# A one-layer decoder trunk: the recurrence's products on crossed quarters of the array, its operands brought back by transfers, a split gate product, and a third token list made by comparison

## The diff under test

Gate product: up-weights and gate activations are split into high and low float32r parts once, and og is made by four one-pass products in place of two float32 ones. The remaining 32 rows are held three times on 96 partitions, as high, low and high, so that one product does their three terms; for this, unit 2 is made 96 wide by copies.

Recurrence: for pairs 4 to 7 (g = 1) the rows and columns of the small products are crossed, so that the four products of one n lie on four quarters of the array; loops go n outside, g inside. b, k and v are stored to DRAM by pair in the first stage, read back by 24 transfers into the crossed layout, and each chunk is turned by 4 transposes of 128 partitions. The q and y banks alternate with the u banks from chunk to chunk. The wait for all stores moves from the end of the first stage to the engines of the second that need it. The units' vector work is spread over the solve by an estimate of its work, and chunk 0 takes 1.5 filler units into its midst.

Experts: expert 2's list is made like expert 1's, and its gather goes out before the lists are scattered.

```diff
+                for i in range(3):
+                    sp.dma_start(up_g[1][32 * i:32 * i + 32, :], w_gate_up[0, 128:160, :]).then_inc(up_in, 16)
...
+                def store_rows(j):
+                    for done, arr, scr in ((v2_ok, rkv[:, 16 + j, :], v_scr), (kh_ok, rkv[:, 8 + j, :], k_scr), (bh_ok, aa[:, j, :], b_scr)):
+                        sp.wait_ge(done, j + 1)
+                        sp.dma_start(scr[:, j, :], arr).then_inc(rows_out, 16)
...
-                    nc.tensor.matmul(bank[5][:, :], up_g[:, 0, cs], lora[:, 1, :], start=True, stop=False)
-                    nc.tensor.matmul(bank[5][:, :], up_g[0:32, 1, cs], lora[0:32, 2, :], start=False, stop=True).then_inc(og_mm, 1)
+                    if j == 0:
+                        pe.wait_ge(up_ok, 2)
+                        pe.wait_ge(gate_ok, 2)
+                    nc.tensor.matmul(bank[5][:, :], up_hi[:, cs], g_hi[:, :], start=True, stop=False)
+                    nc.tensor.matmul(bank[5][:, :], up_hi[:, cs], g_lo[:, :], start=False, stop=False)
+                    nc.tensor.matmul(bank[5][:, :], up_lo[:, cs], g_hi[:, :], start=False, stop=False)
+                    nc.tensor.matmul(bank[5][:, :], up_rest[0:96, cs], g_rest[0:96, :], start=False, stop=True).then_inc(og_mm, 1)
...
+            def row_bank(c):
+                return 2 * (c % 2)
+            def crossed(h, g):
+                return slice(HD * (h ^ g), HD * (h ^ g) + HD)
+            def first_rows(h, g):
+                return slice(HD * (h ^ g) + C * g, HD * (h ^ g) + C * g + C)
+            def second_rows(h, g):
+                return slice(HD * (h ^ g) + C * (1 - g), HD * (h ^ g) + C * (1 - g) + C)
...
+                pairs_stored(pool)
                 nc.gpsimd.memset(state[:, :, :], 0.0).then_inc(clear, 1)
+                pool.wait_ge(m_in, 16)
+                for half in range(2):
+                    for h in range(2):
+                        src = slice(HD * h + C * half, HD * h + C * half + C)
+                        for g in range(2):
+                            js = slice(HP * g, HP * g + HP)
+                            nc.gpsimd.dma_start(turn_bk[half][first_rows(h, g), js, :], b_scr[src, js, :]).then_inc(rows_in, 16)
+                            nc.gpsimd.dma_start(turn_bk[half][second_rows(h, g), js, :], k_scr[src, js, :]).then_inc(rows_in, 16)
+                            nc.gpsimd.dma_start(turn_v[half][second_rows(h, g), js, :], v_scr[src, js, :]).then_inc(rows_in, 16)
...
-                    for h in range(2):
-                        for half in range(2):
-                            src = slice(HD * h + C * half, HD * h + C * half + C)
-                            to = slice(C * half, C * half + C)
-                            for kind, arr in ((0, bh), (1, kh)):
-                                rs = slice(HD * h + C * kind, HD * h + C * kind + C)
-                                nc.vector.transpose(lbx[c % 2][rs, :, to], arr[src, :, cs]).then_inc(turned, 1)
-                            nc.vector.transpose(uv[c % 2][HD * h + C:HD * h + 2 * C, :, to],
-                                                v[src, :, cs]).then_inc(turned, 1)
-                turn_chunk(0)
+                    for half in range(2):
+                        to = slice(C * half, C * half + C)
+                        nc.vector.transpose(lbx[c % 2][:, :, to], turn_bk[half][:, :, cs]).then_inc(turned, 1)
+                        nc.vector.transpose(uv[c % 2][:, :, to], turn_v[half][:, :, cs]).then_inc(turned, 1)
...
-                    if posted < BEFORE - 1 and 10 * (posted - DONE + 1) <= 3 * n:
+                    work += 2 * (STEP + 2 * left * later)
+                    if posted < BEFORE - 1 and work >= TILE * (posted - DONE):
+                        work += 2200
                         post(posted)
...
+                turn_chunk(0)
...
-                    for g in range(2):
-                        pe.wait_ge(q_ok, 2 * c + g + 1)
-                        if c >= 1:
-                            pe.wait_ge(u_ok, 4 * (c - 1) + 2 * g + 2)
-                        for n in range(HP):
+                    pe.wait_ge(tt_in[x], 64 * (c // 2 + 1))
+                    pe.wait_ge(q_ok, 2 * c + 2)
+                    if c >= 1:
+                        pe.wait_ge(y_ok, 8 * (c - 1) + 8)
+                    for n in range(HP):
+                        for g in range(2):
                             j = HP * g + n
                             for h in range(2):
-                                us = slice(HD * h, HD * h + C)
-                                last = nc.tensor.matmul(bank[2 + g][us, HD * n:HD * n + HD], ttx[x][us, j, :], qs[us, j, :], start=True, stop=True)
-                        last.then_inc(u_mm, 1)
+                                us = first_rows(h, g)
+                                last = nc.tensor.matmul(bank[2 - row_bank(c) + g][us, HD * n:HD * n + HD], ttx[x][us, j, :], qs[us, j, :], start=True, stop=True)
+                            if n == HP - 1:
+                                last.then_inc(u_mm, 1)
...
+                nc.gpsimd.indirect_dma_start(xg[0][:, :], None, hn_scr, bass.IndirectOffsetOnAxis(ap=toks_first[:, 1:2], axis=0)).then_inc(xg_in[0], 16)
                 pool.wait_ge(S["zeroed"], 16)
...
-                pe.wait_ge(S["picks_ok"], 2 * TT)
-                for i in range(TT):
-                    last = nc.tensor.matmul(FIRST[:, 0:1], picks[1][:, i, :], token_f[:, i:i + 1], start=(i == 0), stop=(i == TT - 1))
+                pe.wait_ge(S["picks_ok"], 3 * TT)
+                for e in range(1, 3):
+                    for i in range(TT):
+                        last = nc.tensor.matmul(FIRST[:, e - 1:e], picks[e][:, i, :], token_f[:, i:i + 1], start=(i == 0), stop=(i == TT - 1))
```

More of the change, by code:

```diff
@@ L158, in col @@
             return pcol[:, bass.ds(at + j, n)]
+        b_scr, k_scr, v_scr = (dram(n, [P, PAIRS, T]) for n in ("b_scr", "k_scr", "v_scr"))
         KVN, RAWS, RING = 16, 5, 4
         LORA, K_U, R_U, V_U, FILL = 0, 3, 4, 5, 27
-        UNITS = [(w_in, 3 * D, P), (w_in, 3 * D + P, P), (w_in, 3 * D + 2 * P, 32)]
+        UNITS = [(w_in, 3 * D, P), (w_in, 3 * D + P, P), (w_in, 3 * D + 2 * P, 3 * 32)]
         for j in range(PAIRS):
@@ L214, in high @@
                 act.wait_ge(used, u - RING + 1)
+            if u == 2:
+                for i in range(2):
+                    nc.scalar.activation(w_hi[:, u % RING, :, 32 * i:32 * i + 32], raw[:, n % RAWS, :, 0:32], ACT.Copy)
+                nc.scalar.activation(w_hi[:, u % RING, :, 64:96], raw[:, n % RAWS, :, 0:32], ACT.Copy).then_inc(split_hi, 1)
+                return
             nc.scalar.activation(w_hi[:, u % RING, :, 0:wide], raw[:, n % RAWS, :, 0:wide], ACT.Copy).then_inc(split_hi, 1)
@@ L219, in low @@
             eng.wait_ge(split_hi, u + 1)
+            if u == 2:
+                for i in range(2):
+                    ops.tensor_tensor(w_lo[:, u % RING, :, 32 * i:32 * i + 32], raw[:, n % RAWS, :, 0:32],
+                                      w_hi[:, u % RING, :, 32 * i:32 * i + 32].bitcast(F32), ALU.subtract)
+                ops.tensor_tensor(w_lo[:, u % RING, :, 64:96], raw[:, n % RAWS, :, 0:32], w_hi[:, u % RING, :, 64:96].bitcast(F32),
+                                  ALU.subtract).then_inc(split_lo, 1)
+                return
             ops.tensor_tensor(w_lo[:, u % RING, :, 0:wide], raw[:, n % RAWS, :, 0:wide], w_hi[:, u % RING, :, 0:wide].bitcast(F32),
@@ L251, in build_trunk @@
             up_da = a.sb("up_da", [P, D])
-            up_g = a.sb("up_g", [P, 2, D])
+            g_hi = a.sb("g_hi", [P, T], F32R)
+            g_lo = a.sb("g_lo", [P, T], F32R)
+            g_rest = a.sb("g_rest", [P, T], F32R)
+            up_hi = a.sb("up_hi", [P, D], F32R)
+            up_lo = a.sb("up_lo", [P, D], F32R)
+            up_rest = a.sb("up_rest", [P, D], F32R)
             not_first = a.sb("not_first", [P, T])
-            causal = a.sb("causal", [P, 2, C])
-            ssq, w_log, bonus, og, decay, r_t = (a.sb(n, [P, T]) for n in ("ssq", "w_log", "bonus", "og", "decay", "r_t"))
+            causal = a.sb("causal", [P, 3, C])
+            og, r_t = rkv[:, 4, :], rkv[:, 5, :]
+            ssq, w_log, bonus, decay = (a.sb(n, [P, T]) for n in ("ssq", "w_log", "bonus", "decay"))
             lb = a.sb("lb", [P, NCH, 2, C])
@@ L258, in build_trunk @@
             sc = [a.sb(f"sc{u}", [P, NCH, 2, C]) for u in range(2)]
+            up_g = [sc[u][:, :, :, :].rearrange("p c a t -> p (c a t)") for u in range(2)]
             squares += [lq[u][:, :, :, :].rearrange("p c a t -> p (c a t)") for u in range(2)]
@@ L350, in _ @@
                 load_raw(sp, KVN + 36)
+                store_rows(PAIRS - 1)
                 store_scores(PAIRS - 1)
                 load_raw(sp, KVN + 37)
[L353 to L358, removed]
             @block.tensor
@@ L362, in _ @@
                 pe.wait_ge(consts, 1)
-                pe.wait_ge(prow_in, 16 * (len(rows) + 1))
```

(101 more changed lines are left out.)

96 lines of the change are left out of this document (60 added, 36 removed).

## The program it belongs to

```python
p = rms_norm(x, norm_mix) @ w_in                      # r, k, v, decay, aaa, gate (160 wide), conv, gates
og = sigmoid(gd) @ w_gate_up                          # (512 x 160) @ (160 x 1024)
def step(S, inp):                                     # 16 heads x 64, 512 tokens
    r_t, w_t, k_t, v_t, a_t, b_t = inp
    sa = einsum('bhvk,bhk->bhv', S, a_t)
    S = S * w_t + sa[..., None] * b_t + v_t[..., None] * k_t
    y = einsum('bhvk,bhk->bhv', S, r_t)
...
for e in range(16):                                   # experts: 128 slots each, tokens gathered by list
    he = silu(n @ wg[e]) * (n @ wu[e])
    out = out + combine[:, e:e + 1] * (he @ wd[e])
```

## Where the time went without the edit

| | |
|---|---|
| time, median of 3 | 1279.54 us |
| profiled execution, time / span | 1288.5 / 1286.6 us |
| TensorE products busy | 1197.7 us, 93% |
| VectorE / ScalarE busy | 831.8 us, 65% / 602.8 us, 47% |
| mean granted TensorE clock | 0.968 |
| DMA read / written | 207.54 / 35.17 MB |
| recurrence, first to last chunk | 366.8 to about 620 us |

### Profiler output for the unedited kernel

How to read it: one execution, slowest core, us unless ns; L and a number is a source line. 1 busy time by engine, 2 the same in 40 slices (tenths; PEclk the granted TensorE clock), 3 DMA queues, 4 the chain that set the end, 5 groups by cost and what they waited for, 6 DMA issues and landing times. The chain is left out here.

```text
span 1286.6 us, 19503 instructions
## 1 busy us (share of the span) xinstructions
PE 1197.7 (93%) x7908; PEld 950.9 (74%) x7908; DVE 831.8 (65%) x1312; ACT 602.8 (47%) x893; POOL 58.1 (5%) x99
## 2 busy tenths in 40 slices
PE   7999999998789999989899999989876999999993
PEld 6977767777578888777577887757765887888872
DVE  2035765657857886768576543342455899998986
ACT  4146666642122222222453233143454888888872
POOL 1000000000010000000000000000020000000011
PEclk9999999999899999999899999999987999999996
DMA  9473544554443335443654442310099999999965
GB/s 282 137 230 107 151 136 123 156 158 117 118 138 82 102 103 136 135 136 96 241 184 149 130 149 67 111 53 17 1 296 329 396 397 399 394 399 397 402 240 191
DMA packets 234456, 244.00 MB, mean 190 GB/s; under 512 B 51139, under 2 KB 176221, under 8 KB 233085
## 3 DMA queue, kind: packets, MB, share of 16 engines
q1 hardware_dynamic: 229492, 228.53, 54.1%
q0 software_dynamic: 4736, 14.16, 3.1%
q10 hardware_dynamic: 137, 0.04, 0.0%
HBM read 207.54 MB, written 35.17 MB: 189 GB/s over the span
## 5 line engine op out<-in xcount | busy, mean ns | idle before, releaser
L225 PE MATMUL bank<-xn_hi,w_hi 128*128 128x512 f32 (+1 forms) x664 | 282.0, 425 | 12.1 <-DVE conv_y L870 8.6
L227 PE MATMUL bank<-xn_hi,w_lo 128*128 128x512 f32 (+1 forms) x664 | 263.0, 396 | 0.0
L226 PE MATMUL bank<-xn_lo,w_hi 128*128 128x512 f32 (+1 forms) x664 | 261.5, 394 | 0.0
L220 DVE TENSOR_TENSOR w_lo<-raw,w_hi 128x1024 fp32r<-128x1024 f32 (+1 forms) x107 | 130.3, 1217 | 178.1 <-ACT w_hi L215 177.3
L215 ACT ACTIVATE w_hi<-raw 128x1024 fp32r<-128x1024 f32 (+1 forms) x107 | 111.7, 1046 | 109.9 <-PE bank L227 109.6
L225 PEld LDWEIGHTS bank<-xn_hi,w_hi 128*128 128x128 f32 (+1 forms) x664 | 125.3, 189 | 50.1 <-issue 11.8
L226 PEld LDWEIGHTS bank<-xn_lo,w_hi 128*128 128x128 f32 (+1 forms) x664 | 125.5, 189 | 32.0 <-issue 6.9
L227 PEld LDWEIGHTS bank<-xn_hi,w_lo 128*128 128x128 f32 (+1 forms) x664 | 125.4, 189 | 29.6
L1062 DVE TENSOR_TENSOR xn_lo<-piece,xn_hi 128x1024 fp32r<-128x1024 f32 x76 | 89.2, 1217 | 2.8 <-ACT xn_hi L1057 2.1
L1057 ACT ACTIVATE xn_hi<-piece 128x1024 fp32r<-128x1024 f32 x76 | 77.8, 1059 | 18.3 <-PE bank L1662 16.1
L1660 PE MATMUL bank<-xn_hi,x_hi 128*128 128x512 f32 x188 | 76.9, 409 | 3.1 <-DVE xn_lo L1062 3.1
(11 more groups left out here) (348 smaller groups left out, 2060.6 us busy)
## 6 DMA issues: line engine op xcount, KB each, us to landing
raw<-in_w_in SPq DMA_DIRECT2D x66, 512.0 KB, 4.2
piece<-in_w_e_up SPq DMA_DIRECT2D x11, 2048.0 KB, 13.4
piece<-in_w_e_gate SPq DMA_DIRECT2D x9, 2048.0 KB, 14.9
piece<-in_w_e_down SPq DMA_DIRECT2D x9, 2048.0 KB, 14.4
rkv<-in_w_e_gate SPq DMA_DIRECT2D x7, 2048.0 KB, 14.5
rkv<-in_w_e_down SPq DMA_DIRECT2D x7, 2048.0 KB, 14.3
rkv<-in_w_e_up SPq DMA_DIRECT2D x5, 2048.0 KB, 13.5
raw<-in_wkv_mem SPq DMA_DIRECT2D x16, 512.0 KB, 4.2
```

The costliest lines, as they stand in the source:

```text
L220: ops.tensor_tensor(w_lo[:, u % RING, :, 0:wide], raw[:, n % RAWS, :, 0:wide], w_hi[:, u % RING, :, 0:wide].bitcast(F32), ALU.subtract).th ...
L225: nc.tensor.matmul(out[0:wide, :], w_hi[:, n, k, 0:wide], hi[:, k, :], start=first, stop=False)
L226: nc.tensor.matmul(out[0:wide, :], w_hi[:, n, k, 0:wide], lo[:, k, :], start=False, stop=False)
L227: return nc.tensor.matmul(out[0:wide, :], w_lo[:, n, k, 0:wide], hi[:, k, :], start=False, stop=end)
```

## A guess before measuring

The prediction took TensorE to bound the kernel almost everywhere the change acts. Gains of 8 + 25 + 4 + 10 + 13 = 60 us, 5 kept back, gave 1224 us, 1204 to 1245 in eight of ten cases.

## On the chip

The kernel needs nearly the same time, 0.4% less.

The changed kernel takes 1276.49 us (median of 8 runs, 1272.46 to 1280.34), the kernel before 1281.49 us on the same chips (median of 8). The ratio is 0.996, 95% interval 0.9944 to 0.9976: 5 us faster, where 55 us were forecast.

The account below looks back on a forecast made before the run.

Parts of the forecast that it names:

- Gate product, said to bring 8 us: First stage: four one-pass products replace two float32 ones, eight times; 9 us saved less about 1 us for longer split chain.
- Recurrence, said to bring 25 us: Recurrence's small products on TensorE: crossed quarters run four at a time, 16 to 37 us over 16 chunks, 25 taken.
- 4 by VectorE's fewer transposes: Recurrence: VectorE gives up eight of twelve transposes a chunk, which should also shorten the last chunks, 4 us.
- left open whether products on the same 64 rows gain: Recurrence: three of five groups share 64 rows and gain only if different output columns suffice; 1.0 to 2.3 us a chunk.
- The new order of posts and the waits moved off the stage's end take most of it ...: 10 us: Ahead of the recurrence: most of TensorE's waits, 8.6 us for conv_y and 3.5 at stage start, go; solve arrives last.
- the way to end slower: Read-back starves weight loads of eleven units (32 us), small products do not overlap, experts meet weight stream: 1300 us; slower 0.04.
- Experts, said to bring 13 us: Experts: 11.0 us wait for third token list and about 3 us low clock go; extra picks and products cost 1.
- this rival, the experts meeting the weight stream: Experts: they meet the weight stream instead of the token list; part of the 1300 us slow case, slower given 0.04.
- the 5 us that the forecast kept back: Whole kernel: 5 us held back from the summed 60 us gain for new waits.

## Afterwards

### Why it became 5 us and not 55

The main cause: the change makes the recurrence 26.3 us shorter, but the stretch ahead of it (from the second stage's start to the first chunk of the recurrence, chunk 0) 21.8 us longer, 95.0 us against 73.2. Most of that is its read-back of b, k and v, 6.29 MB sent in one burst of 24 transfers. With the same transfers sent one by one as the convolution units go on, and nothing else changed, the stretch took 79.0 us and the kernel 1262.64 us in place of 1276.49. During the burst a 512 KB load of weights took 28.8 us to land (4.1 us before the change) and the 256 KB store of a convolution result 26.8 us (4.3 us before); TensorE waited 22.7 us. The 5.8 us that pacing leaves are about the size of a new wait at chunk 0, 6.3 us there and 6.9 us in the burst kernel: the change turns that chunk's b, k and v behind the solve, where the kernel before turned them ahead of it. No run moved this step.

Point by point:

- Gate product, said to bring 8 us. Right in kind, 2 us short: a group takes 1.13 us in place of 2.10, 7.8 us over eight, less a wait of 1.7 us for the split operands of the first pair of heads; the first stage ends 5.8 us earlier.
- Recurrence, said to bring 25 us by packing the small products and 4 by VectorE's fewer transposes. Nearly right in sum, 26.3 us, but not in its parts. It was left open whether products on the same 64 rows gain when their output columns differ. They do: a group takes 0.62 us in place of 1.08. Four of the five groups gained 0.46 us and the fifth 0.18, over 16 chunks about 32 us, less about 5 us of waits that TensorE has more in this stretch (17.6 us against 12.8). With only the loop order turned back, so that two quarters of the array work at a time and not four, a group took 0.90 us and the recurrence 10.5 us more; whether the quarters or the banks that alternate bring this was not told apart. That VectorE's relief shortens the recurrence by itself is not shown: TensorE waited only 2.5 us for VectorE in the recurrence before the change. The relief keeps VectorE from holding the shorter chunks: with 24 narrow transposes a chunk in place of four wide ones, the recurrence took 20 us more and VectorE was 84.5% busy in place of 66.9%.
- "The new order of posts and the waits moved off the stage's end take most of it ...: 10 us", where posts are the vector work that follows a convolution unit. This is the step that failed, by 32 us: forecast 10 us shorter, measured 21.8 longer. The wait at the stage's start stayed at 3.3 us (3.5 before). The new order of the vector work brought nothing that shows: with the round trip of b, k and v left out altogether, the solve ended 71.0 us behind the stage's start, against 68.7 before the change. What held the solve was not named: ScalarE's wait for the store of conv_y, 36.4 us in the kernel before, a row of its waits that was not weighed. With the read-back paced and nothing else, this wait was 39.6 us and chunk 0 began at 367.2 us against 366.8 before the change. With that store sent two units earlier as well, the wait was gone, chunk 0 began at 357.3 and the kernel took 1253.01 us. And the burst's cost was put at nothing in the sum. It stood only in the way to end slower, there at 32 us, about 3 us for each of eleven units; what the burst and the moved turn did together was 21.8.
- Experts, said to bring 13 us: mis-sized by about 10. The wait of 11.0 us did go, but at most 3 us came of it: with the third list made the old way the kernel took 1279.09 us, 2.6 us more, with overlapping intervals against the kernel before. From 1000 to 1200 us the stream of weights runs at 398 GB/s before and after. Waits for split weights rose from 3.3 to 10.2 us; with a quarter of each later piece left out they fell to 3.2 and the kernel took 1268.93 us. The forecast knew this rival, the experts meeting the weight stream, and gave it to the slow end only.

In sum, the two traces differ by 13.4 us where 55 were forecast. The missing 42 us are 32 on the stretch ahead of the recurrence, 9 on the experts, 2 on the gate product, 3 on the recurrence and 1 between it and routing, less the 5 us that the forecast kept back. The medians keep 5 us of the 13.4, since the trace of the kernel before ran 7 us above its median.

The burst's reach fits how the queues take turns. A packet of the read-back held 5.5 KB on average (6.29 MB in 1152), one of the loads and stores beside it 0.6 KB (1.31 MB in 2224). The Trainium skill, "DMA: Bandwidth & Descriptors", section "Queues, rings and completion order", says that each DMA engine goes round its queues packet by packet; by that rule a queue of small packets gets few bytes beside one of large packets. The trace agrees. From 310 to 322 us both queues had work, and each moved nearly the same number of packets, but the burst moved 2.41 MB and the loads and the store 0.22 (packets, MB, share of the engines' time):

```profile
q0 software_dynamic: 437, 2.41, 91.4%
q1 hardware_dynamic: 436, 0.22, 11.4%
```

That packet size is the cause was not tried by itself.

The packing fits too. The Trainium skill, "TensorE: Matmul & The Clock Gate", section "Measured speedup vs the span model", lists speedups for tiles side by side in columns as well as in rows; the trace agrees for tiles of 64 rows by 64 columns: with the crossed layout a group of sixteen took 0.90 us with two quarters in turn and 0.62 us with all four, two of which share their rows.

### What to carry to other kernels

Before adding a bulk transfer, list what else must land while it is in flight, and send it in parts paced by the consumer of those loads: here the same 6.3 MB cost 14 us more as a burst than paced. Where an engine waits for a store of a single buffer, look at what its issuing queue does ahead of that store, and weigh this wait first, since every engine in order behind it inherits it: sending the store two units sooner was worth 9.6 us here. When operands move behind a long step, as chunk 0's transposes did behind the solve, look for who waits for them. A wait removed ahead of a stretch that streams at its full rate can come back as a wait for the stream: of 11.0 us at most 3 were kept here, while a quarter fewer bytes brought 7.6.

### What the runs showed of the hardware that was not expected

- Small products on the same 64 rows gain when their output columns differ and their order goes round all four quarters: sixteen of them took 0.62 us, against 0.90 us with the same layout and two quarters at a time, and 1.08 us before. The order also makes the banks alternate; the two were not told apart.
- A burst of transfers of 32 partitions by 8 KB kept the DMA engines nearly all busy but moved 220 GB/s (window of 300 to 320 us, the loads beside it included), where expert weights move at 398 GB/s. Why it is so slow stays open.
- One wide transpose of 128 partitions by 256 takes 0.40 to 0.43 us, as long as one of 32 partitions by 256 took before (0.39 to 0.43): here four times the partitions cost nothing more. One of 32 by 128 takes 0.26 to 0.30 us, more than half.
